# A ring slot in two halves with a gap: weight transfers in 4096 byte elements instead of 8192

## The chip, the cores and the metric

The kernel runs on all 8 cores of one Trainium2 chip. Every core runs the same program on its own copy of the weights and on its own 32 of the 256 positions; no core talks to another. The metric is the device time of the slowest core in microseconds. A core has engines that run on their own: TensorE (PE; its weight loads are PEld), VectorE (DVE), ScalarE (ACT), GpSimd (POOL), and SyncE (SP), which here only issues the transfers; 16 DMA engines carry them out.

## The reference

One decoder layer in float32 with D = 1024, 256 positions and a feed-forward width of 4096. Cut to what matters:

```python
proj = jnp.einsum('bsd,de->bse', x, w_in[l])              # 1024 x 2560
q, k, v, xr, gr = jnp.split(proj, [512, 1024, 1536, 2048], axis=-1)
attn = moba_attention(q, k, v)                            # 8 heads, causal, ALiBi
xr = causal_depthwise_conv(xr, conv_w[l], conv_b[l])      # 4 taps
lru = rg_lru(xr, w_rg[l], b_rg[l], w_ig[l], b_ig[l], lru_lambda[l]) * jax.nn.gelu(gr)
mix = jnp.einsum('bse,ed->bsd', jnp.concatenate([attn, lru], axis=-1), w_out[l])
x = layer_norm(DEEPNORM_ALPHA * x + mix, ln1_g[l], ln1_b[l])
h = jnp.square(jax.nn.relu(jnp.einsum('bsd,df->bsf', x, w_up[l]) + b_up[l]))
h = jnp.einsum('bsf,fd->bsd', h, w_down[l]) + b_down[l]
x = layer_norm(DEEPNORM_ALPHA * x + h, ln2_g[l], ln2_b[l])
```

The weights are w_in (10 MB), w_out (4 MB), w_up and w_down (16 MB each). Every core needs all of them once.

## The kernel before, in words

Each core computes keys, values and the recurrence for every position up to its own, and the rest only for its own 32 positions (`OWN`). The weights are cut on the host into 46 chunks of 1 MB (`N_CHUNKS`), each laid out in HBM as 128 rows of 2048 floats (`CHUNK`), one row for each SBUF partition: chunks 0 to 9 are w_in, 10 to 13 w_out, 14 to 29 w_up, 30 to 45 w_down.

The chunks pass through a ring of 17 slots of 128 x 2048 floats (`ring`, L72). Chunk n goes to slot n % 17 (`slot`, L153). SP issues all loads in order: x (1 MB), chunk 0, small row constants, parameters, chunk 1, the gate weights, and then the rest (L184 to L202). From chunk 17 on it first waits until TensorE is done with the chunk that had the slot (`used`, L160 and L194). The last chunk is loaded in four pieces (L197): its first 1024 columns, and three parts of the rest (`LAST`), so that the matmuls at the end can start on the first of them. The last two slots hold, at the start, the row constants as one stretch of 2560 floats on 4 partitions (`rows`, L77); they are spread over the partitions by matmuls (L252) before chunk 15 may be issued (L192).

TensorE waits for a chunk (`arrived`, L156) and multiplies. A weight chunk is seen through `rearrange` as 2 blocks of 8 k-tiles (`channels`, L257), 4 k-tiles of 512 columns (`own_rows` L303 and `values` L324), 2 k-tiles of 1024 columns (L370 and `down` L411), or 4 groups of 512 columns (`up`, L392). In each case no tile that one matmul reads crosses column 1024. The order of stages on TensorE is: recurrence inputs and keys (L259), gates (L292), keys, queries (L305), values (L325) with scores between them, gate branch (L305), attention (L359), output projection (L372), first LayerNorm, up projection (L394), down projection (L417), last LayerNorm. `keep_busy` (L437) adds transposes whose result is not used behind some of the last down steps. The orders are written out by hand; no scheduler is involved.

Of the kernel before, what the change touches and what calls it, by code (L numbers as in the profile page):

```python
# [23 lines left out]
P = 128  # L24
# [15 lines left out]
LAST = [(0, QW // 2), (QW // 2, QW * 3 // 4), (QW * 3 // 4, QW)]  # L40
CHUNK = 2048
RING = 17
BLK = 64
# [19 lines left out]
def hybrid_layer(nc, xt_d, w_in_d, w_out_d, w_up_d, w_dn_d, gate_d, par_d, rows_d, out_d):  # L63
    with ExitStack() as ctx:
# [6 lines left out]

        ring = sb("ring", [P, RING, CHUNK])  # L72
        xt = sb("xt", [P, KT, SEQ])
        xq = sb("xq", [P, QW])
        par = sb("par", [P, N_PAR])

        rows = ring[0:G, RING - 2:, :].rearrange("p r c -> p (r c)")[:, 0:N_ROWS]  # L77
        ident = sb("ident", [P, P])
# [74 lines left out]
        def slot(n):  # L153
            return ring[:, n % RING, :]

# [26 lines left out]
        def _(sy):  # L182

            sy.dma_start(xt[:, :, :], xt_d).then_inc(xt_in, 16)  # L184
            sy.dma_start(slot(0), w_in_d[0]).then_inc(slot_in[0], 16)
            sy.dma_start(rows, rows_d).then_inc(rows_in, 16)
            sy.dma_start(par[:, :], par_d).then_inc(par_in, 16)
            for n in range(1, N_CHUNKS):
# [6 lines left out]
                if n == N_CHUNKS - 1:  # L195

                    for h, c in enumerate([slice(0, D)] + [slice(D + G * a, D + G * b) for a, b in LAST]):  # L197
                        sy.dma_start(slot(n)[:, c], src[:, c]).then_inc(last_in[h], 16)
                else:
                    sy.dma_start(slot(n), src).then_inc(slot_in[n % RING], 16)  # L200
                if n == 1:
# [47 lines left out]
        def _(pe):  # L249
# [5 lines left out]
            def channels(chunk, j, dst, done):  # L255

                w = slot(chunk).rearrange("p (a k c) -> p a k c", a=2, k=KT)  # L257
                for k in range(KT):
                    i = pe.matmul(dst, w[:, j % 2, k, :], xt[:, k, :], start=k == 0, stop=k == KT - 1)  # L259
                i.then_inc(done, 1)  # L260
# [37 lines left out]
            def own_rows(chunk, dst, done):  # L298

                for k in range(KT):  # L300
                    if k % 4 == 0:
                        pe.wait_ge(*arrived(chunk + k // 4))
                    w = slot(chunk + k // 4).rearrange("p (k c) -> p k c", k=4)  # L303
                    for g in range(G):
                        i = pe.matmul(dst[g * OWN:(g + 1) * OWN, 0:P], xt[:, k, FIRST_OWN:],  # L305
                                      w[:, k % 4, g * P:(g + 1) * P], start=k == 0, stop=k == KT - 1)
                i.then_inc(done, 1)
# [11 lines left out]
            def values(s):  # L319

                for k in range(KT):
                    if s == 0 and k % 4 == 0:
                        pe.wait_ge(*arrived(V0 + k // 4))
                    w = slot(V0 + k // 4).rearrange("p (k c) -> p k c", k=4)  # L324
                    i = pe.matmul(bank[4 + s][:, :], xt[:, k, s * P:(s + 1) * P], w[:, k % 4, :], start=k == 0,  # L325
                                  stop=k == KT - 1)
# [38 lines left out]
            for n, k in enumerate(OUT_TILES):  # L365
                if n % 2 == 0:
                    pe.wait_ge(*arrived(OUT0 + n // 2))
                if n == JT:
                    pe.wait_ge(att_out, 1)
                w = slot(OUT0 + n // 2).rearrange("p (k c) -> p k c", k=2)  # L370
                for g in range(G):
# [17 lines left out]
            def up(u, k):  # L389

                pe.wait_ge(*arrived(UP0 + u * KT + k))
                w = slot(UP0 + u * KT + k).rearrange("p (g c) -> p g c", g=G)  # L392
                for g in range(G):
                    i = pe.matmul(bank[4 + u][g * OWN:(g + 1) * OWN, :], x1_t[:, k % 2, (k // 2) * OWN:(k // 2 + 1) * OWN],  # L394
                                  w[:, g, :], start=k == 0, stop=k == KT - 1)
                i.then_inc(up_used, 1)
# [7 lines left out]
            def down(f):  # L404
# [4 lines left out]
                elif f % 2 == 0:  # L409
                    pe.wait_ge(*arrived(n))  # L410
                w = slot(n)[:, (f % 2) * D:(f % 2 + 1) * D]  # L411
                u, g0, b = f // 16, f // 4 % 4, f % 4
# [354 lines left out]
```

## Time and profile before

| | |
|---|---|
| median of 3 runs | 161.45 us (160.5 to 162.4) |
| profiled execution, its own time | 161.91 us |
| its span, slowest core (0) | 160.2 us |
| spans of the cores | 158.2 to 160.2 us |
| PE busy | 121.1 us (76%) |
| DVE, ACT, POOL busy | 32.2, 29.6, 6.1 us |
| moved by the DMA engines | 49.87 MB in 7649 packets, mean 311 GB/s |
| share of the load and store queue | 92.9% of 16 engines' span |

The span runs from the first to the last instruction of a core, and the time of an execution is somewhat longer. In the page's rows of digits the span is cut into 40 slices of 4 us; a digit is a busy share in tenths. The DMA row is the mean over the core's 16 DMA engines. A packet is what one DMA engine moves for one contiguous element; small packets of a few bytes mark the end of a transfer on each engine. "us to landing" is counted from the issue on SP to the completion. Shares are worked out from the packets' records, which overlap by a few ns, so a share can be a little over 1.

### The profile page before, as it was taken

Reading aid. Unit: us, or ns where it says so; the run is one execution under the profiler, and the core shown is the slowest. Engines: PE = TensorE matmul, PEld = TensorE weight load, DVE = VectorE, ACT = ScalarE, POOL = GpSimd, SP = SyncE. Lnnn points to the kernel's source line nnn. Section 1 sums busy time; section 2 is a strip of 40 time slices with the busy share of each in tenths; the row PEclk is TensorE's granted clock in tenths of the full one; section 3 lists DMA queues with packets and bytes.
Section 4 is the critical chain, followed back from the end, with each engine's and each line's share of the span. In section 5 each row is a group of like instructions: output and inputs, shape, how many; then the busy total and the mean of one; then the engine's idle time right before and its main releaser. Section 6 shows DMA issues by size and latency. Waiting matters only on the chain.

```text
span 160.2 us, 2081 instructions; the slowest of 8 cores (158.2 to 160.2 us)
## 1 busy us (share of the span) xinstructions
PE 121.1 (76%) x897; PEld 64.3 (40%) x897; DVE 32.2 (20%) x89; ACT 29.6 (19%) x56; POOL 6.1 (4%) x22
## 2 busy tenths in 40 slices
PE   0029999999999899999669986668734765669770
PEld 0017868568888643456312220013211211213340
DVE  0007029930020466303320300030000000000023
ACT  3000020320499724244110010000100000000000
POOL 7000700000000000000000000000000000000000
PEclk9999999978999999999968987555775555556885
DMA  4999999999999999999999999999999999999800
GB/s 121 250 318 297 342 350 315 344 348 333 352 358 331 321 354 346 340 340 352 342 338 340 264 321 348 319 327 352 331 338 350 340 352 340 335 342 350 256 28 33
DMA packets 7649, 49.87 MB, mean 311 GB/s; under 512 B 980, under 2 KB 1364, under 8 KB 1748
## 3 DMA queue, kind: packets, MB, share of 16 engines
q1 hardware_dynamic: 7640, 49.74, 92.9%
q8 instruction: 7, 0.11, 0.3%
q14 instruction: 2, 0.02, 0.1%
HBM read 49.60 MB, written 0.13 MB: 310 GB/s over the span
## 4 chain that ended last, share of the span: by engine, by line
DMA 45%; PE 44%; SPq 7%; DVE 2%; issue 1%; ACT 0%
DMA ring<-w_dn_dram 22%; PE bank L259 20%; DMA ring<-w_up_dram 17%; PE bank L325 9%; SPq L200 6%; DMA ring<-w_in_dram 6%; PE bank L252 3%; PE bank L305 2%; PE bank L292 2%; PE bank L372 2%; PE bank L417 2%; PE bank L394 1%; PE bank L359 1%; PE bank L339 1%; PE bank L437 0%
## 5 line engine op out<-in xcount | busy, mean ns | idle before, releaser
L259 PE MATMUL bank<-xt,ring 128*128 128x256 f32 x128 | 33.1, 423 | 11.2 <-DMA ring<-w_in_dram 11.2
L417 PE MATMUL bank<-ring,decay 128*32 128x256 f32 (+2 forms) x272 | 27.3, 538 | 14.1 <-DMA ring<-w_dn_dram 13.9
L259 PEld LDWEIGHTS bank<-xt,ring 128*128 128x128 f32 x128 | 27.2, 215 | 17.1 <-issue 11.1
L394 PE MATMUL bank<-ring,root 128*32 128x512 f32 x128 | 19.7, 756 | 4.6 <-DMA ring<-w_up_dram 4.1
L417 PEld LDWEIGHTS bank<-ring,decay 128*32 128x32 f32 x272 | 9.1, 143 | 30.0 <-DMA ring<-w_dn_dram 21.5
L325 PE MATMUL bank<-ring,xt 128*128 128x512 f32 x32 | 14.2, 595 | 0.0
L394 PEld LDWEIGHTS bank<-ring,root 128*32 128x32 f32 x128 | 3.8, 125 | 18.2 <-DMA ring<-w_up_dram 9.8
L680 DVE BATCH_NORM_STATS2 part_stats<-bank 128x6 f32<-128x256 f32 x1 | 0.4, 432 | 46.8 <-PE bank L417 46.8
L325 PEld LDWEIGHTS bank<-ring,xt 128*128 128x128 f32 x32 | 5.9, 191 | 7.1 <-issue 7.1
L534 ACT ACTIVATE dev<-neg_var,eps 128x1 f32<-128x1 f32 x1 | 0.3, 294 | 42.6 <-DVE neg_var L689 42.6
L532 ACT COPY decay<-bank 128x512 f32<-128x512 f32 x2 | 1.2, 586 | 31.4 <-PE bank L401 31.4
L668 DVE TENSOR_TENSOR gate_r<-bank,spread 128x512 f32<-128x512 f32 x2 | 1.4, 692 | 23.6 <-PE bank L394 23.6
L581 DVE SCALAR_TENSOR_TENSOR xc<-xrp,par,xc 128x256 f32<-128x256 f32 x12 | 5.8, 485 | 0.4
L252 PE MATMUL bank<-ring,spread_w 4*128 4x512 f32 x10 | 4.8, 608 | 0.0
L437 PE MATMUL bank<-ident 128*128 128x128 f32 x21 | 4.4, 337 | 0.0
L475 ACT COPY xrp<-bank 128x256 f32<-128x256 f32 x4 | 1.5, 373 | 14.1 <-PE bank L259 14.1
L437 PEld LDWEIGHTS bank<-ident 128*128 128x128 f32 x21 | 2.6, 160 | 3.6 <-issue 3.6
L597 DVE TENSOR_TENSOR gate_i<-gate_i,xc 128x1024 f32<-128x1024 f32 x1 | 1.2, 1225 | 13.4 <-ACT gate_i L490 13.4
L305 PE MATMUL bank<-ring,xt 128*32 128x128 f32 x128 | 3.9, 274 | 0.0
L305 PEld LDWEIGHTS bank<-ring,xt 128*32 128x32 f32 x128 | 3.4, 110 | 1.1 <-issue 1.1
L372 PE MATMUL bank<-ring,cat 128*32 128x256 f32 x64 | 3.7, 380 | 0.0
L292 PE MATMUL bank<-xc,gate_w 128*128 128x256 f32 x16 | 3.6, 379 | 0.0
(129 smaller groups left out, 80.8 us busy)
## 6 DMA issues: line engine op xcount, KB each, us to landing
ring<-w_up_dram SPq DMA_DIRECT2D x16, 1024.0 KB, 26.0
ring<-w_dn_dram SPq DMA_DIRECT2D x15, 1024.0 KB, 33.6
ring<-w_in_dram SPq DMA_DIRECT2D x10, 1024.0 KB, 21.5
ring<-w_out_dram SPq DMA_DIRECT2D x4, 1024.0 KB, 33.9
xt<-xt_dram SPq DMA_DIRECT2D x1, 1024.0 KB, 6.8
ring<-w_dn_dram SPq DMA_DIRECT2D x1, 512.0 KB, 32.8
prob<-gates_dram SPq DMA_DIRECT2D x1, 256.0 KB, 12.7
ring<-w_dn_dram SPq DMA_DIRECT2D x1, 256.0 KB, 30.6
```

Of the source, the lines that this page charges most:

```text
L200: sy.dma_start(slot(n), src).then_inc(slot_in[n % RING], 16)
L252: pe.matmul(bank[2 + n][:, :], spread_w[:, :], rows[:, 512 * n:512 * (n + 1)], start=True, stop=True).then_inc(spread_ok, 1)
L259: i = pe.matmul(dst, w[:, j % 2, k, :], xt[:, k, :], start=k == 0, stop=k == KT - 1)
L292: i = pe.matmul(bank[(0, 1, 6, 7)[j]][:, n * SEQ:(n + 1) * SEQ], gate_w[:, n, j, :], xc[:, j * SEQ:(j + 1) * SEQ], start=True, stop=True)
L305: i = pe.matmul(dst[g * OWN:(g + 1) * OWN, 0:P], xt[:, k, FIRST_OWN:], w[:, k % 4, g * P:(g + 1) * P], start=k == 0, stop=k == KT - 1)
L325: i = pe.matmul(bank[4 + s][:, :], xt[:, k, s * P:(s + 1) * P], w[:, k % 4, :], start=k == 0, stop=k == KT - 1)
L339: i = pe.matmul(bank[2 + n][g * OWN:(g + 1) * OWN, 0:SEQ], qt[:, h, :], kt[:, h // 2, :], start=True, stop=True)
L372: i = pe.matmul(bank[3][g * OWN:(g + 1) * OWN, 0:QW], cat[:, k, :], w[:, n % 2, g * QW:(g + 1) * QW], start=n == 0, stop=n == KT - 1)
L394: i = pe.matmul(bank[4 + u][g * OWN:(g + 1) * OWN, :], x1_t[:, k % 2, (k // 2) * OWN:(k // 2 + 1) * OWN], w[:, g, :], start=k == 0, stop=k ...
L417: i = pe.matmul(bank[1][g * OWN:(g + 1) * OWN, a:c], h_t[:, u, b, g0 * OWN:(g0 + 1) * OWN], w[:, G * a + g * (c - a):G * a + (g + 1) * (c ...
L437: pe.transpose(bank[7][:, 0:P], ident[:, :], ident[:, :])
L581: V.scalar_tensor_tensor(dst, xrp[:, j, t:t + SEQ], par[:, c:c + 1], bias_t[:, j, :] if t == 0 else dst, ALU.mult, ALU.add).then_inc(conv_ ...
```

## The change

A slot becomes two halves of 1024 floats with 16 floats of unused space behind each (`HALF`, `GAP`). The ring grows from 2048 to 2080 floats for a slot and partition. `slot` gives the two halves without the gaps, and the source is seen in two halves as well (`halves`), so that a partition's row of a 1 MB transfer is two destination stretches of 4096 bytes, 4160 bytes apart. In the source the two are still neighbours. All views of a chunk get the half as a dimension of its own. The pieces of the last chunk have the same sizes as before. The row constants now lie across the last two slots with their gaps, still in one stretch.

```diff
--- before.py
+++ after.py
@@ -39,6 +39,8 @@
 UB = FF // (G * 512)
 LAST = [(0, QW // 2), (QW // 2, QW * 3 // 4), (QW * 3 // 4, QW)]
 CHUNK = 2048
+HALF = CHUNK // 2
+GAP = 16
 RING = 17
 BLK = 64
 WARM = {23: 3, 24: 3, 25: 3, 26: 3, 27: 6, 29: 3}
@@ -69,12 +71,12 @@
             return ctx.enter_context(nc.semaphore(name))
 
 
-        ring = sb("ring", [P, RING, CHUNK])
+        ring = sb("ring", [P, RING, 2, HALF + GAP])
         xt = sb("xt", [P, KT, SEQ])
         xq = sb("xq", [P, QW])
         par = sb("par", [P, N_PAR])
 
-        rows = ring[0:G, RING - 2:, :].rearrange("p r c -> p (r c)")[:, 0:N_ROWS]
+        rows = ring[0:G, RING - 2:, :, :].rearrange("p r h c -> p (r h c)")[:, 0:N_ROWS]
         ident = sb("ident", [P, P])
         mean_w = sb("mean_w", [P, P])
         spread_w = sb("spread_w", [G, P])
@@ -151,7 +153,11 @@
 
 
         def slot(n):
-            return ring[:, n % RING, :]
+            return ring[:, n % RING, :, 0:HALF]
+
+        def halves(src):
+
+            return src.rearrange("p (h c) -> p h c", h=2)
 
         def arrived(n):
 
@@ -182,7 +188,7 @@
         def _(sy):
 
             sy.dma_start(xt[:, :, :], xt_d).then_inc(xt_in, 16)
-            sy.dma_start(slot(0), w_in_d[0]).then_inc(slot_in[0], 16)
+            sy.dma_start(slot(0), halves(w_in_d[0])).then_inc(slot_in[0], 16)
             sy.dma_start(rows, rows_d).then_inc(rows_in, 16)
             sy.dma_start(par[:, :], par_d).then_inc(par_in, 16)
             for n in range(1, N_CHUNKS):
@@ -194,10 +200,11 @@
                     sy.wait_ge(*used(n - RING))
                 if n == N_CHUNKS - 1:
 
-                    for h, c in enumerate([slice(0, D)] + [slice(D + G * a, D + G * b) for a, b in LAST]):
-                        sy.dma_start(slot(n)[:, c], src[:, c]).then_inc(last_in[h], 16)
+                    sy.dma_start(slot(n)[:, 0, :], src[:, 0:D]).then_inc(last_in[0], 16)
+                    for h, (a, b) in enumerate(LAST):
+                        sy.dma_start(slot(n)[:, 1, G * a:G * b], src[:, D + G * a:D + G * b]).then_inc(last_in[1 + h], 16)
                 else:
-                    sy.dma_start(slot(n), src).then_inc(slot_in[n % RING], 16)
+                    sy.dma_start(slot(n), halves(src)).then_inc(slot_in[n % RING], 16)
                 if n == 1:
                     sy.dma_start(gate_c, gate_d).then_inc(gate_in, 16)
             sy.wait_ge(y_ok, 1)
@@ -254,7 +261,7 @@
 
             def channels(chunk, j, dst, done):
 
-                w = slot(chunk).rearrange("p (a k c) -> p a k c", a=2, k=KT)
+                w = slot(chunk).rearrange("p a (k c) -> p a k c", k=KT)
                 for k in range(KT):
                     i = pe.matmul(dst, w[:, j % 2, k, :], xt[:, k, :], start=k == 0, stop=k == KT - 1)
                 i.then_inc(done, 1)
@@ -300,10 +307,10 @@
                 for k in range(KT):
                     if k % 4 == 0:
                         pe.wait_ge(*arrived(chunk + k // 4))
-                    w = slot(chunk + k // 4).rearrange("p (k c) -> p k c", k=4)
+                    w = slot(chunk + k // 4).rearrange("p h (k c) -> p h k c", k=2)
                     for g in range(G):
                         i = pe.matmul(dst[g * OWN:(g + 1) * OWN, 0:P], xt[:, k, FIRST_OWN:],
-                                      w[:, k % 4, g * P:(g + 1) * P], start=k == 0, stop=k == KT - 1)
+                                      w[:, k // 2 % 2, k % 2, g * P:(g + 1) * P], start=k == 0, stop=k == KT - 1)
                 i.then_inc(done, 1)
 
             own_rows(Q0, bank[4], q_ok)
@@ -321,8 +328,8 @@
                 for k in range(KT):
                     if s == 0 and k % 4 == 0:
                         pe.wait_ge(*arrived(V0 + k // 4))
-                    w = slot(V0 + k // 4).rearrange("p (k c) -> p k c", k=4)
-                    i = pe.matmul(bank[4 + s][:, :], xt[:, k, s * P:(s + 1) * P], w[:, k % 4, :], start=k == 0,
+                    w = slot(V0 + k // 4).rearrange("p h (k c) -> p h k c", k=2)
+                    i = pe.matmul(bank[4 + s][:, :], xt[:, k, s * P:(s + 1) * P], w[:, k // 2 % 2, k % 2, :], start=k == 0,
                                   stop=k == KT - 1)
                 i.then_inc(v_ok, 1)
 
@@ -367,7 +374,7 @@
                     pe.wait_ge(*arrived(OUT0 + n // 2))
                 if n == JT:
                     pe.wait_ge(att_out, 1)
-                w = slot(OUT0 + n // 2).rearrange("p (k c) -> p k c", k=2)
+                w = slot(OUT0 + n // 2)
                 for g in range(G):
                     i = pe.matmul(bank[3][g * OWN:(g + 1) * OWN, 0:QW], cat[:, k, :],
                                   w[:, n % 2, g * QW:(g + 1) * QW], start=n == 0, stop=n == KT - 1)
@@ -389,10 +396,10 @@
             def up(u, k):
 
                 pe.wait_ge(*arrived(UP0 + u * KT + k))
-                w = slot(UP0 + u * KT + k).rearrange("p (g c) -> p g c", g=G)
+                w = slot(UP0 + u * KT + k).rearrange("p h (g c) -> p h g c", g=2)
                 for g in range(G):
                     i = pe.matmul(bank[4 + u][g * OWN:(g + 1) * OWN, :], x1_t[:, k % 2, (k // 2) * OWN:(k // 2 + 1) * OWN],
-                                  w[:, g, :], start=k == 0, stop=k == KT - 1)
+                                  w[:, g // 2, g % 2, :], start=k == 0, stop=k == KT - 1)
                 i.then_inc(up_used, 1)
 
             def turn_h(u):
@@ -408,7 +415,7 @@
                     pe.wait_ge(last_in[f % 2], 16)
                 elif f % 2 == 0:
                     pe.wait_ge(*arrived(n))
-                w = slot(n)[:, (f % 2) * D:(f % 2 + 1) * D]
+                w = slot(n)[:, f % 2, :]
                 u, g0, b = f // 16, f // 4 % 4, f % 4
                 for m, (a, c) in enumerate(LAST if last else [(0, QW)]):
                     if m > 0:
```

On SP, the queue that issues the transfers, the order is the same. Before, ring is the ring of slots, and a size is partitions x floats:

```order
L184 DMA xt<-xt_dram 128x2048
L185 DMA ring<-w_in_dram 128x2048
L186 DMA ring<-rows_dram 4x2560
L187 DMA par<-par_dram 128x36
L200 DMA ring<-w_in_dram 128x2048
L202 DMA prob<-gates_dram 128x512
L200 DMA ring<-w_in_dram 128x2048 x8
L200 DMA ring<-w_out_dram 128x2048 x4
L200 DMA ring<-w_up_dram 128x2048 x16
L200 DMA ring<-w_dn_dram 128x2048 x15
L198 DMA ring<-w_dn_dram 128x1024
L198 DMA ring<-w_dn_dram 128x512
```

And with the change:

```order
L190 DMA xt<-xt_dram 128x2048
L191 DMA ring<-w_in_dram 128x2x1024
L192 DMA ring<-rows_dram 4x2560
L193 DMA par<-par_dram 128x36
L207 DMA ring<-w_in_dram 128x2x1024
L209 DMA prob<-gates_dram 128x512
L207 DMA ring<-w_in_dram 128x2x1024 x8
L207 DMA ring<-w_out_dram 128x2x1024 x4
L207 DMA ring<-w_up_dram 128x2x1024 x16
L207 DMA ring<-w_dn_dram 128x2x1024 x15
L203 DMA ring<-w_dn_dram 128x1024
L205 DMA ring<-w_dn_dram 128x512
```

Nothing moved; the 45 whole chunks have a third dimension, the two halves, and x and the pieces of the last chunk have not.

## Rows read from the trace of the kernel before

**Rows 1.** The page, part 2: DMA share in 40 slices, rate, packets.
```profile
DMA  4999999999999999999999999999999999999800
GB/s 121 250 318 297 342 350 315 344 348 333 352 358 331 321 354 346 340 340 352 342 338 340 264 321 348 319 327 352 331 338 350 340 352 340 335 342 350 256 28 33
DMA packets 7649, 49.87 MB, mean 311 GB/s; under 512 B 980, under 2 KB 1364, under 8 KB 1748
```

**Rows 2.** Stretches: PE, PEld, DVE, ACT, POOL busy; PE clock, DMA share, GB/s.
```profile
0.00:70.00 70.00, 58.24 (x283) 40.52 (x283) 23.01 (x60) 23.31 (x44) 6.10 (x22) 0.98 0.96 320
10.00:152.00 142.00, 117.65 (x844) 62.28 (x844) 29.98 (x81) 28.07 (x54) 3.18 (x8) 0.81 0.99 334
40.00:50.00 10.00, 10.00 (x48) 8.81 (x47) 1.23 (x1) 7.63 (x15) 0.00 (x0) 1.00 0.99 350
117.00:152.00 35.00, 23.22 (x194) 8.17 (x194) 0.00 (x0) 0.00 (x0) 0.00 (x0) 0.57 0.98 334
```

**Rows 3.** The chain that ended last, in order: start us, us, what.
```profile
1.24 9.78 DMA ring<-w_in_dram
...
63.17 7.07 PE bank L325 x16
...
77.02 27.48 DMA ring<-w_up_dram
...
116.78 35.27 DMA ring<-w_dn_dram
...
157.57 0.48 DVE y L697
```

**Rows 4.** Waits of PE and SP: who for whom, total us, times, longest.
```profile
PE bank L417 <- DMA ring<-w_dn_dram: 13.9, 13, 2.7
...
PE bank L394 <- DMA ring<-w_up_dram: 4.1, 4, 1.5
...
SPq L200 <- PE bank L325: 15.2, 1, 15.2
```

**Rows 5.** Transfers by line: KB each, us to landing; ns to issue.
```profile
ring<-w_dn_dram SPq DMA_DIRECT2D x15, 1024.0 KB, 33.6
...
L200 SPq DMA_DIRECT2D ring<-w_dn_dram x15: 327/2496/4604, 77.9 to 116.8; - x15
```

**Rows 6.** DMA totals of 20:144, 147.9:150.2, 151.5:152.5, 157.9:160.1 us.
```profile
DMA packets 5738, 41.83 MB, mean 337 GB/s; under 512 B 638, under 2 KB 638, under 8 KB 638
...
q1 hardware_dynamic: 5730, 41.72, 99.2%
...
DMA packets 142, 0.55 MB, mean 240 GB/s; under 512 B 15, under 2 KB 15, under 8 KB 120
...
q1 hardware_dynamic: 142, 0.55, 95.9%
...
DMA packets 73, 0.11 MB, mean 111 GB/s; under 512 B 9, under 2 KB 47, under 8 KB 73
...
q1 hardware_dynamic: 73, 0.11, 29.3%
...
DMA packets 144, 0.13 MB, mean 60 GB/s; under 512 B 16, under 2 KB 144, under 8 KB 144
...
q1 hardware_dynamic: 144, 0.13, 17.3%
```

**Rows 7.** 20 to 148 us on core 4 and core 7, the extremes of eight.
```profile
20.00:148.00 128.00, 106.33 (x793) 53.94 (x795) 27.15 (x64) 27.49 (x52) 0.00 (x0) 0.78 1.00 337
...
20.00:148.00 128.00, 106.54 (x804) 54.92 (x802) 27.15 (x64) 27.49 (x52) 0.53 (x1) 0.80 1.00 339
```

**Rows 8.** The page's head.
```profile
span 160.2 us, 2081 instructions; the slowest of 8 cores (158.2 to 160.2 us)
```

**Rows 9.** Later stretches, columns as in rows 2.
```profile
90.00:100.00 10.00, 7.79 (x60) 1.71 (x52) 1.39 (x2) 0.59 (x1) 0.00 (x0) 0.81 1.00 310
...
120.00:130.00 10.00, 5.80 (x48) 1.78 (x48) 0.00 (x0) 0.00 (x0) 0.00 (x0) 0.50 1.01 345
130.00:140.00 10.00, 6.49 (x56) 2.27 (x60) 0.00 (x0) 0.00 (x0) 0.00 (x0) 0.50 1.00 340
...
153.00:154.00 1.00, 1.00 (x15) 0.50 (x11) 0.00 (x0) 0.00 (x0) 0.00 (x0) 0.81 0.10 37
```

## The prediction, made before the changed kernel was run

> **What bounds the kernel now.** I read the DMA lines of the page first, since 49.87 MB pass in one span of 160.2 us. The reader is to see that after the first slices the 16 DMA engines are marked 9 in every slice up to the 38th, and that the rate there is nearly level between 320 and 350 GB/s [rows 1]. The table by stretches says the same with numbers: from 10 us to 152 us the DMA share is 0.99, and it is 0.99 where TensorE is busy for the whole stretch (40 to 50 us) and 0.98 where it is busy for two thirds of it (117 to 152 us) [rows 2]. The chain of waits then shows which of the two sets the end. Up to 77 us it runs through matmuls, but the transfers never stop under them; from 77.02 us it runs through the w_up transfers (27.48 us) and from 116.78 us through the w_down transfers (35.27 us), up to 152.06 us, and only 3 us of matmuls and 3 us of the last LayerNorm come behind, up to 158.05 us [rows 3]. TensorE waits 13 times for a w_down transfer and 4 times for a w_up transfer [rows 4]. So the stream of weights is the bound: a microsecond more or less in the stream is a microsecond in the end. A slower stream passes on 1:1. A faster one does too as long as TensorE can follow, and it has some 12 us of idle time in its 35 us between 117 and 152 us [rows 2].
>
> Could the ring stop the stream in the first half, where TensorE holds slots? SP's longest wait is one of 15.2 us for the second half of the value projection [rows 4], which ends at 70.24 us [rows 3]; until then chunk 23 cannot be issued. The first 70 us moved 22.4 MB (320 GB/s) [rows 2]; issued by then are x and 23 chunks of 1.05 MB each and 0.3 MB of small things, 25.5 MB. So 3.1 MB, 9 us at 338 GB/s, still lie in the queue: the ring does not stop the stream now, and would not with a stream 4% faster (0.9 MB less in the queue).
>
> **What the change does to the transfers.** 45 transfers of 1 MB (10 w_in, 4 w_out, 16 w_up, 15 w_down) [rows 5] go from 128 elements of 8192 bytes to 256 of 4096. That is 45 x 128 = 5760 more elements, 360 on each of 16 engines. Bytes, addresses in HBM and their order stay: the two halves of a partition's row are neighbours in the source. The last chunk's four transfers, x, the small inputs, all matmuls' shapes and all waits are unchanged.
>
> **What an element costs when nothing holds the engines up.** Two stretches of the trace have engines that run free. At the store of y, 144 packets with 60 GB/s x 2.2 us = 0.131 MB keep the engines busy for 17.3% of 16 x 2.2 us = 6.09 us; at the end of the stream, 73 packets with 0.111 MB take 29.3% of 16 x 1.0 us = 4.69 us [rows 6]. Scaled to the bytes of the first, the second is 5.53 us and 86 packets. So 58 packets more cost 0.56 us: **9.7 ns for a packet**, and (6.09 us - 144 x 9.7 ns) / 0.131 MB = 35.8 ns for a KB (1000 bytes). An 8192 byte element run free is 293 + 10 = 303 ns; as two halves it is 313 ns.
>
> **What an element costs in the stream.** From 20 to 144 us the share is 99.2% of 16 x 124 us = 1968 us of engine time, for 5738 packets of which 5100 are large [rows 6]. Less some 6 us for the small ones that is 385 ns for 8192 bytes: 82 ns, a fifth, are stalls. And they come from what the engines share, not from the engine: all cores run at 337 to 339 GB/s in the long stretch [rows 7], and at the end, when few engines are left, the stalls are gone [rows 6].
>
> **The sum.** Two ends: if a stall is lengthened by nothing and shortened by nothing, 360 x 9.7 ns = **+3.5 us**. If the shared part is what limits, an engine that needs 10 ns longer for itself waits 10 ns less, and the change is **0**. The second end is nearer to the rows, since the same rate stands on eight cores in every long stretch, and an engine on its own would move 8192 B / 303 ns x 16 = 433 GB/s. But the shared part is not equally full at all times, since one stretch of 10 us moves at 310 and another at 350 GB/s with the same share [rows 2, 9], so some of the cost may show; I take a small part of the upper end, about a ninth: +0.4 us. The profiled execution took 161.91 us, of which 1.7 us lie outside its span [rows 8]; the median of the runs shown is 161.45 us, 0.3% lower. From the median: 161.45 + 0.4 = **161.9 us**.
>
> The other parts go at nothing. SP's issue: a DMA that finds room takes 0.33 us to issue, one that finds the queue full 2.5 to 4.6 us [rows 5]; twice 0.33 us stays far below the 3.1 us that 1.05 MB takes at 338 GB/s. If the queue counts elements, it holds fewer transfers ahead: a w_down transfer lands 33.6 us after its issue now [rows 5], and with half of that 17 us are still in hand, so nothing should run dry. The first chunk has its wait exposed, 9.78 us up to 11.02 us [rows 3]: 8 more elements on an engine are 0.08 us, and doubled issue times of the first few at most 0.4 us, in part beside the transfer of x. The gap costs TensorE nothing, as no matmul reads across a half in weight chunks. The tail behind the last arrival is unchanged, and so is the clock of TensorE there: 0.5 between 120 and 140 us, before the warm-up transposes, and 0.81 at the end [rows 9].
>
> **Rivals.**
>
> *Faster: the stream gets a better rate with 4096 byte elements.* Stalls would be shorter because an engine sits at one place of HBM for half as long. For it: a fifth of engine time is stall, and the stream's rate wanders from 310 to 350 GB/s in 10 us stretches, so 350 GB/s is reachable [rows 2, 9]. Against it: nothing in the order of addresses changes. If the long stretches ran at 350 instead of 338 GB/s, 144 us of stream would lose 144 x (1 - 338/350) = 4.9 us: 161.45 - 4.9 = 156.5 us. A third of that is more likely, around 159 us. The Trainium skill (DMA: Bandwidth & Descriptors, the section on the iDMA fabric) gives about 702 GB/s for two cores that share a stack, both loading 1 MiB per DMA in 4 KiB rows; that is 351 GB/s a core against the 338 of this trace with 8 KB elements, and by it the time would be about 156 us.
>
> *Slower by the free-running cost.* The stalls are independent delays, so that every added element adds its 9.7 ns. For it: the stream is 99% busy engines, and nothing shows that an engine waits less when it works more. Against it: the equal rates. It gives 161.45 + 3.5 = 165 us, and passes the 1% from about half of the cost on. A second cause of the same size: a half starts 4160 bytes behind the last one, at multiples of 64 bytes; no row shows a destination like that. The Trainium skill (DMA: Bandwidth & Descriptors, How a descriptor splits into AXI transactions) says that a transaction has to start from a 256 byte boundary, and bytes ahead of the start still cost; if that holds for the write side, an estimate from it is 3 beats in 128 on average, 2.3% of an element's free time.
>
> *Much slower: a stall falls on a packet, not on bytes.* The old kernel has 4096 byte elements in its last chunk. Between 147.9 and 150.2 us, where they make up most of the packets, the engines are 95.9% busy and move 240 GB/s [rows 6]. At 250 GB/s for a full share, 47.2 MB would take 189 us instead of 140 us: a time above 200 us. This is the far end. Those elements skip every second 4096 bytes of the source, which those of the change don't, and this is why I give it little and leave it out of the range; a weak form (one added element in ten stalls by another 82 ns: 360 x 8 ns = 3 us) lies inside.
>
> *The change does not do what it says.* If the hardware already cuts 8192 byte elements, or joins the halves, nothing changes. The page speaks against the first: 7649 - 1748 = 5901 packets have 8 KB or more, which is 46 x 128 plus a few [rows 1]. It would give 161.45 us.
>
> **How the numbers follow.** Within 1% (159.8 to 163.1 us; about what this measurement can tell from no change): 0.43, of which 0.04 for a change without effect. Faster: 0.26. Slower: 0.31, of which 0.25 for the free-running cost or the destination's start, 0.06 for stalls by packet. The range runs from the full faster case, 156.5 us, to the full cost of the slower one with a little of the other, 165.5 us; beyond it lie most of the 0.06 and the ends of the others.
>
> **What would show it.** Packets: some 13,400 in place of 7649, nearly all large ones under 8 KB. The rate from 20 to 144 us: 337 to 339 GB/s if stalls absorb the cost; 330 with the free-running cost; 345 and more in the faster case. Busy time per 4096 byte element: near 193 ns in the first case. The chain must still pass through the same waits, and the 8 us behind the last arrival must be unchanged. I am wrong if the rate of the stream moves by more than 1%, and wrong in the place if the rate is the same and the end moves, by the ring, the first chunk or the clock in the tail.

## The result

The changed kernel takes 163.81 us (median of 4 runs, 162.97 to 164.32) where the one before, in the same series, takes 161.31 us. The ratio is 1.016, with a 95% interval of 1.012 to 1.020: slower by 2.5 us. A second series (label again, below) gives 1.013 (1.010 to 1.017).

The head of the page of after, its rate in 40 slices, its packets and its load queue, the lines that answer to [rows 1, 8]:

```profile
span 162.6 us, 2081 instructions; the slowest of 8 cores (159.7 to 162.6 us)
...
DMA  4999999999999999999999999999999999999910
GB/s 125 253 286 314 341 348 339 342 351 340 354 337 282 311 315 316 350 352 311 348 356 333 357 334 256 313 332 318 357 352 335 343 354 343 340 346 267 244 47 32
DMA packets 13409, 49.87 MB, mean 307 GB/s; under 512 B 980, under 2 KB 1364, under 8 KB 13268
...
q1 hardware_dynamic: 13400, 49.74, 93.4%
```

5760 packets came on top, and all but 141 are under 8 KB: the change did what it says. The DMA digits are as full as before. The rates are not evenly lower. They stand at 337 to 354 GB/s in slices 5 to 12, then fall to 282 to 316 in slices 13 to 16 (49 to 65 us), recover, and fall again to 256 in slice 25 (98 to 102 us).

The table has the mean rate of the eight cores in GB/s by stretch, each mean from the eight rows that the view by stretches gives for it. It is the main evidence of this document:

| us | before | changed | again | planes | pitch | shallow | stream8 | stream4 |
|---|---|---|---|---|---|---|---|---|
| 12 to 48 | 337 | 338 | 333 | 334 | 337 | 338 | 337 | 335 |
| 48 to 68 | 341 | **318** | **318** | **320** | 340 | 340 | 340 | **325** |
| 68 to 86 | 338 | 341 | 337 | 337 | 338 | 337 | 336 | 339 |
| 86 to 96 | 322 | 343 | 337 | 338 | 327 | 328 | 341 | 339 |
| 96 to 116 | 331 | **315** | **320** | **320** | 335 | 334 | 339 | **323** |
| 116 to 144 | 345 | 345 | 339 | 338 | 343 | 341 | 340 | 342 |

The four kernels with 4096 byte elements are the changed one, again, planes and stream4. In the first 36 us of steady stream the changed kernel is level with the one before, though some four in ten of its packets are additional there too (up to 50 us it has 4114, the one before 2379). Against before it then moves (341 - 318) GB/s x 20 us = 0.46 MB less by 68 us, which is 1.4 us; wins 0.2 us back up to 86 us and 0.6 us from 86 to 96 us, where before has a weak stretch of its own; and loses 1.0 us from 96 to 116 us. That is some 1.5 us by 144 us. The rest of the 2.5 us falls behind it, in the last 3 MB and, on the slowest core, in TensorE's tail.

The levels outside the troughs are not the same in all runs. again and planes, with 4096 byte elements, have 333 and 334 GB/s from 12 to 48 us; pitch and shallow, run in the same series with 8192 byte elements, have 337 and 338. From 116 to 144 us it is 339 and 338 against 343 and 341. Together that is some 0.7 us. So the first trace alone would say that the added elements cost nothing outside the troughs, and these say that up to a third of the loss may lie there.

Single rows of the first trough, 52 to 66 us (busy us of PE, PEld, DVE, ACT, POOL with their instructions, granted clock, DMA share, GB/s); the lowest and the highest core of before:

```profile
52.00:66.00 14.00, 13.39 (x123) 7.10 (x122) 8.13 (x15) 8.15 (x15) 0.00 (x0) 1.00 0.99 339
...
52.00:66.00 14.00, 13.39 (x109) 6.67 (x102) 8.81 (x17) 6.92 (x13) 0.00 (x0) 1.00 1.01 349
```

and of after:

```profile
52.00:66.00 14.00, 13.39 (x118) 6.79 (x110) 8.82 (x17) 7.17 (x13) 0.00 (x0) 1.00 0.97 302
...
52.00:66.00 14.00, 13.39 (x102) 6.55 (x95) 8.81 (x17) 6.70 (x13) 0.00 (x0) 1.00 1.00 314
```

TensorE is busy for the same 13.39 us in all of them and the DMA share is full; only the rate is a tenth lower, on every core at once.

The chain of waits of after goes much the same way as in [rows 3] up to the last transfers (start us, us, what):

```profile
1.25 10.37 DMA ring<-w_in_dram
...
62.90 7.06 PE bank L332 x16
...
82.22 23.40 DMA ring<-w_up_dram
...
126.57 23.50 DMA ring<-w_dn_dram
...
153.04 1.47 PE bank L444 x6
154.52 1.54 PE bank L424 x16
...
159.97 0.49 DVE y L704
```

But its last transfer ends at 150.1 us, ahead of the 152.1 us of before, and from there TensorE works without a gap. Its six transposes of `keep_busy` (L444) start at 153.0 us, just as the last chunk but one lands, and the matmuls of that chunk start behind them at 154.5 us. In the kernel before they start at 152.1 us, as soon as it has landed. When the weights are complete is told by the landing of the last piece (first and last start, then us from issue to landing; before first, then after):

```profile
L198 SPq DMA_DIRECT2D ring<-w_dn_dram x4: 2363/2810/5727, 120.5 to 131.5; - x4
...
DMA to landing us min/median/max: 23.2/27.9/32.8
```
```profile
L205 SPq DMA_DIRECT2D ring<-w_dn_dram x3: 1284/1502/2675, 135.3 to 139.3; - x3
...
DMA to landing us min/median/max: 16.7/17.8/20.1
```

The last piece lands at 131.5 + 23.2 = 154.7 us before and at 139.3 + 16.7 = 156.0 us with the change, each on its slowest core: 1.3 us later. The span is 2.4 us longer, so on this core a further 1.1 us falls in TensorE's tail. On the mean of the eight cores the completion events of the two traces put the last piece at 153.3 and 155.2 us, 1.9 us apart, and the mean span grows by 1.9 us too (158.9 to 160.9 us). So the loss of a typical core is in the stream; the slowest core adds a part of its own.

### The profile page after: what moved, and what is told of

Read it like the earlier page. It is cut to its first block, busy times and chain, and to the rows that moved or that the text cites. A ratio compares the mean times of both kernels' runs of the same rounds, so it can differ in the third digit from the quotient of the medians.

```text
span 162.6 us, 2081 instructions; the slowest of 8 cores (159.7 to 162.6 us)
## 1 busy us (share of the span) xinstructions
PE 123.2 (76%) x897; PEld 65.3 (40%) x897; DVE 32.2 (20%) x89; ACT 29.7 (18%) x56; POOL 6.1 (4%) x22
## 4 chain that ended last, share of the span: by engine, by line
PE 46%; DMA 35%; SPq 15%; DVE 2%; issue 1%; ACT 0%
PE bank L266 20%; DMA ring<-w_dn_dram 14%; DMA ring<-w_up_dram 14%; SPq L207 14%; PE bank L332 9%; DMA ring<-w_in_dram 6%; PE bank L424 3%; PE bank L259 3%; PE bank L312 2%; PE bank L379 2%; PE bank L299 2%; PE bank L444 2%; PE bank L401 1%; PE bank L366 1%; PE bank L346 1%
## 5 line engine op out<-in xcount | busy, mean ns | idle before, releaser
L266 PE MATMUL bank<-xt,ring 128*128 128x256 f32 x128 | 32.2, 415 | 11.8 <-DMA ring<-w_in_dram 11.8
L424 PE MATMUL bank<-ring,decay 128*32 128x256 f32 (+2 forms) x272 | 29.1, 571 | 12.1 <-DMA ring<-w_dn_dram 12.1
L266 PEld LDWEIGHTS bank<-xt,ring 128*128 128x128 f32 x128 | 26.6, 210 | 17.4 <-issue 11.7
L444 PE MATMUL bank<-ident 128*128 128x128 f32 x21 | 5.7, 416 | 0.0
L444 PEld LDWEIGHTS bank<-ident 128*128 128x128 f32 x21 | 3.5, 205 | 4.5 <-issue 4.5
## 6 DMA issues: line engine op xcount, KB each, us to landing
ring<-w_dn_dram SPq DMA_DIRECT2D x15, 1024.0 KB, 22.8
ring<-w_dn_dram SPq DMA_DIRECT2D x1, 512.0 KB, 22.1
```

Of the source, the lines that this page charges most:

```text
L424: i = pe.matmul(bank[1][g * OWN:(g + 1) * OWN, a:c], h_t[:, u, b, g0 * OWN:(g0 + 1) * OWN], w[:, G * a + g * (c - a):G * a + (g + 1) * (c ...
L444: pe.transpose(bank[7][:, 0:P], ident[:, :], ident[:, :])
```

## The experiments

Four theories stood at the start. A: each added element costs its engine a few ns, wherever it stands (the second rival of the prediction). B: the halves disturb the stream at fixed places. C: elements that start off a 256 byte boundary in SBUF cost. D: the queue holds fewer transfers and that costs. Theory E came out of the first four runs.

**again**, the changed kernel unchanged.

> The changed kernel once more, for a second profile and more rounds. In the first profile the stream was level with the one before up to 20 MB (48.3 us against 48.4 us) and then lost in three places: 48 to 64 us (282 to 316 GB/s), 96 to 112 us (256 to 332 GB/s) and the last 3 MB. Theory A (each of the 5760 added elements costs its engine 4 to 5 ns, spread evenly): 338 to 334 GB/s again from 20 to 144 us, but dips at other times; ratio 1.010 to 1.018. Theory B (the halves disturb the stream at fixed places): the dips come back in the same slices. Theory C (half start at multiples of 64 bytes) and D (fewer transfers in the queue) say nothing on this run beyond a ratio of 1.012 to 1.020.

Measured: 1.013 (1.010 to 1.017), and the troughs are back in the same stretches of the table, not elsewhere. From 20 to 148 us it runs at 330 to 332 GB/s on its eight cores. This speaks against A in its even form as the whole cause; the level from 12 to 48 us, 333 GB/s, leaves it a small share. It made me look at what is the same at 50 and 98 us.

**planes**

```diff
-        ring = sb("ring", [P, RING, 2, HALF + GAP])
+        ring = sb("ring", [P, 2 * RING * HALF + TAIL])
+        planes = ring[:, 0:2 * RING * HALF].rearrange("p (h r c) -> p h r c", h=2, r=RING)
...
-            return ring[:, n % RING, :, 0:HALF]
+            return planes[:, :, n % RING, :]
```

> 4096 byte elements as in the change, but without a gap: the two halves of a slot lie in two planes of the ring, 69632 bytes apart, so every element starts at a multiple of 4096 bytes from the ring's start. Theory A (cost of an element): as slow as the change, 1.012 to 1.020, 334 GB/s. Theory C (destination starts off a 256 byte boundary cost): the loss goes away, 0.997 to 1.004, 338 GB/s. Theory D (fewer transfers in the queue): as slow as the change.

Here the two halves of a slot lie in two planes of the ring, and every element starts at a multiple of 4096 bytes from the ring's start. Measured: 1.014 (1.011 to 1.018), same troughs. The loss stays with aligned halves, so C falls, and neither the gap nor the 64 byte offsets matter.

**pitch**

```diff
-        ring = sb("ring", [P, RING, CHUNK])
+        ring = sb("ring", [P, RING, CHUNK + 32])
```

> 8192 byte elements as before, with a slot pitch of 8320 bytes as in the change, so that three in four transfers of a ring turn start off a 256 byte boundary. Theory A and D: no change, 0.997 to 1.003. Theory C: slower, by half of the change's loss or more (half as many starts), 1.006 to 1.016.

Measured: 0.999 (0.996 to 1.001). C falls from this side as well.

**shallow**

```diff
                     sy.wait_ge(*used(n - RING))
+                if n >= 7:
+                    sy.wait_ge(*arrived(n - 7))
```

> The kernel before with one more wait on SP: chunk n is issued only when chunk n-7 has landed, so that 7 transfers are in the queue as in the changed kernel (22.8 us from issue to landing) instead of 10 to 14. Elements of 8192 bytes, no gap. Theory A and C: no change, 0.997 to 1.003, landing some 22 us after the issue. Theory D (a shorter queue makes the engines drift apart less or run dry, and costs the stream): 1.008 to 1.018, with rate 334 GB/s or dips.

Measured: 1.000 (0.996 to 1.003). The transfers of w_down land 22.1 us after their issue, against 33.6 us in [rows 5]. First shallow, then the changed kernel:

```profile
ring<-w_dn_dram SPq DMA_DIRECT2D x15, 1024.0 KB, 22.1
```
```profile
ring<-w_dn_dram SPq DMA_DIRECT2D x15, 1024.0 KB, 22.8
```

So the change does shorten the queue, as the prediction thought possible, and a queue of that length costs nothing. D falls.

**Where the troughs stand.** DMA packets from the start up to 50 us in the changed kernel, up to 87 us in the one before, and up to 30.2 us in the kernel quarters (next):

```profile
DMA packets 4114, 15.58 MB, mean 312 GB/s; under 512 B 388, under 2 KB 388, under 8 KB 3981
```
```profile
DMA packets 4106, 28.17 MB, mean 324 GB/s; under 512 B 579, under 2 KB 579, under 8 KB 707
```
```profile
DMA packets 4067, 8.59 MB, mean 284 GB/s; under 512 B 282, under 2 KB 282, under 8 KB 3935
```

4096 packets are 256 on each of the 16 engines. The bytes differ by a factor of three, and the packets are the same, 2 to 3 us ahead of the first trough of each kernel. The changed kernel passes 256, 512 and 768 packets per engine at 50, 97 and 145 us; the one before passes only 256, at 87 us, ahead of its weak stretch of 86 to 96 us. This is theory E. The next runs were made to break it.

**quarters** (elements of 2048 bytes; all uses of a slot get the quarter as a dimension, and the row constants lie in five places of the last plane)

```diff
-        ring = sb("ring", [P, RING, CHUNK])
+        ring = sb("ring", [P, 4, RING, PART])
```

> Elements of 2048 bytes: a slot's four quarters lie in four planes of the ring. 1565 packets per engine in place of 477 (before) and 837 (the change), so 6 multiples of 256, about one in 27 us, the last one at the very end. Theory E: troughs at some 30, 57, 83, 110 and 137 us; 4 to 5 more than before, 4 to 6.5 us, ratio 1.025 to 1.04. Theory A: 1080 added elements per engine of 4 to 5 ns, 4.3 to 5.4 us, ratio 1.027 to 1.034, with a rate that is evenly lower, 326 GB/s in every stretch. The totals do not tell them apart, the places do.

Measured: 1.052 (1.048 to 1.055), 8.4 us, more than either theory gave. Stretches of core 2, columns as above:

```profile
28.00:32.00 4.00, 4.00 (x10) 1.40 (x8) 3.79 (x10) 2.13 (x4) 0.00 (x0) 0.94 0.98 289
32.00:34.00 2.00, 2.00 (x6) 1.59 (x6) 0.55 (x2) 0.59 (x1) 0.00 (x0) 0.50 1.05 262
34.00:56.00 22.00, 21.39 (x163) 17.82 (x162) 3.14 (x3) 14.14 (x27) 0.00 (x0) 0.98 1.01 327
58.00:60.00 2.00, 2.00 (x6) 0.93 (x5) 1.99 (x4) 0.00 (x0) 0.00 (x0) 1.00 0.98 226
60.00:82.00 22.00, 19.01 (x212) 10.29 (x214) 6.97 (x24) 7.92 (x15) 0.00 (x0) 0.96 1.00 317
84.00:86.00 2.00, 2.00 (x24) 0.64 (x20) 0.00 (x0) 0.00 (x0) 0.00 (x0) 1.00 1.00 267
86.00:108.00 22.00, 15.19 (x88) 2.68 (x78) 1.38 (x2) 0.59 (x1) 0.00 (x0) 0.64 1.00 318
110.00:112.00 2.00, 2.00 (x10) 0.50 (x2) 0.37 (x1) 0.00 (x0) 0.00 (x0) 0.50 0.86 215
112.00:134.00 22.00, 12.18 (x117) 4.42 (x120) 1.44 (x4) 0.59 (x1) 0.00 (x0) 0.66 1.01 324
136.00:138.00 2.00, 1.49 (x16) 0.60 (x16) 0.00 (x0) 0.00 (x0) 0.00 (x0) 0.50 0.97 230
```

The reader is to see five holes of 215 to 267 GB/s, 26 us apart, at 32, 58, 84, 110 and 136 us, each 2 to 2.5 us behind a passage of 256 packets per engine (30, 56, 82, 108 and 134 us), with the share full in four of them: the packets take longer. The 22 us between the holes are not level either, and their means of 317 to 327 GB/s, below the 338 of before, could pass for an even cost of the elements. Cut at the passages they show that they are not (the same core):

```profile
22.00:30.00 8.00, 8.00 (x34) 6.03 (x33) 7.50 (x19) 1.33 (x3) 0.00 (x0) 1.00 1.01 331
30.00:46.00 16.00, 16.00 (x63) 12.64 (x62) 2.52 (x8) 6.82 (x14) 0.00 (x0) 0.89 1.00 301
46.00:54.00 8.00, 7.39 (x105) 6.28 (x104) 3.10 (x3) 7.10 (x15) 0.00 (x0) 1.00 1.03 344
56.00:72.00 16.00, 15.91 (x113) 7.59 (x112) 7.34 (x17) 5.94 (x11) 0.00 (x0) 0.99 0.99 298
```

On the mean of the eight cores the 16 us from 30, 56, 82, 108 and 134 us move at 304, 301, 301, 307 and 307 GB/s, and the 8 us from 22, 46, 72, 98 and 124 us at 340, 336, 334, 338 and 329 GB/s. The slow stretch is some 16 us long, the hole is its start, and ahead of the next passage the stream is nearly back. By an estimate each passage costs (338 - 304) GB/s x 16 us = 0.54 MB or 1.6 us, and five of them are 8 us, nearly the whole loss of 8.4 us. The places are E's, and an even cost per element has none. The size of a passage is larger than I had put it.

**tiny**

```diff
             sy.dma_start(par[:, :], par_d).then_inc(par_in, 16)
+            sy.dma_start(tiny[:, :, :], par_d.rearrange("p (a b) -> p a b", b=3)[:, :, 0:2]).then_inc(tiny_in, 16)
```

> The kernel before, elements of 8192 bytes, with one more transfer at the start: 12 elements of 8 bytes for each partition, 97 packets more on each DMA engine, and no bytes to speak of. Theory E (formed on the first four runs: when the queue has passed a multiple of 256 packets per engine, the stream of all cores slows down 3 us later for some 14 us and loses 1 to 1.3 us; before it passes one at 86.7 us, with the change three at 50, 98 and 146 us): the trough at 90 to 104 us is gone and stands at 54 to 68 us, a second one comes at some 147 us; ratio 1.004 to 1.012. Theory A (each element costs 4 to 5 ns wherever it stands): the trough stays at 90 us, ratio 1.003 to 1.006 (97 packets of 9.7 ns at the most).

Measured: 1.022 (1.018 to 1.026), 3.5 us, well over both. Before first (54 to 68, 88 to 104 and 10 to 20 us), then tiny:

```profile
54.00:68.00 14.00, 13.39 (x61) 5.83 (x51) 7.70 (x17) 6.04 (x10) 0.00 (x0) 1.00 0.99 342
88.00:104.00 16.00, 12.41 (x85) 2.42 (x76) 1.39 (x2) 0.59 (x1) 0.00 (x0) 0.76 1.01 315
10.00:20.00 10.00, 8.84 (x28) 7.35 (x29) 2.82 (x17) 0.58 (x2) 2.95 (x8) 1.00 1.00 318
```
```profile
54.00:68.00 14.00, 13.39 (x64) 5.95 (x60) 7.89 (x17) 6.05 (x10) 0.00 (x0) 1.00 1.00 336
88.00:104.00 16.00, 11.69 (x96) 2.97 (x92) 1.39 (x2) 0.58 (x1) 0.00 (x0) 0.83 0.98 336
10.00:20.00 10.00, 8.09 (x27) 6.81 (x28) 2.82 (x17) 0.58 (x2) 0.00 (x0) 1.00 0.96 278
```

The trough at 90 us is gone, as E says, but the new one at 54 to 68 us is hardly one (336 against 342 GB/s; 335 against 343 on the mean of the eight cores). The 8 byte packets themselves cost some 1.1 us: up to 20 us the eight cores move 254 GB/s on the mean against 272 in before, 0.37 MB less. That is near the 0.9 us of 97 packets at 9.7 ns, so here the added packets were not absorbed. From 20 to 144 us the rate is 337 against 338 GB/s, some 0.4 us; the remaining 2 us fall behind the passage of 512, at 144 us. For 8192 byte elements this run supports E by half.

**grouped8** and **long**

```diff
-            for n in range(1, N_CHUNKS):
+            for n, m in list(zip(STARTS, SIZES))[1:]:
...
-                    sy.dma_start(slot(n), src).then_inc(slot_in[n % RING], 16)
+                    sy.dma_start(ring[:, n % RING:n % RING + m, :], w_d[n:n + m].rearrange("m p c -> p m c")).then_inc(slot_in[n % RING], 16)
```

(grouped8, with a ring of 16 slots; in long the source is laid out so that `src.rearrange("p (m c) -> p m c", m=m)` is one stretch for each partition. m is 1, 2 or 4.)

> A control for the next kernel: weights in transfers of 2 and 4 MB (23 in place of 45 whole ones), ring of 16 slots, elements of 8192 bytes. 455 packets per engine. Both theories: a trough near 90 us as before, ratio 0.995 to 1.01 (chunks arrive in coarser steps).

> The same transfers as the control, but each partition's part of a transfer is one element: 16384 bytes in the transfers of 2 MB, 32768 in those of 4 MB. 244 packets per engine up to the end of the stream, so no multiple of 256 is passed in it. Theory E: no trough at 90 us nor elsewhere, 1 to 1.3 us faster than the control, 0.992 to 0.994 of it. Theory A: some 210 elements fewer, 0.9 us, and the trough at 90 us stays. If hardware cuts elements at 8192 bytes or less, the packets show it and the time is the control's.

Measured: 1.026 (1.021 to 1.030) and 1.028 (1.023 to 1.033). Both are slower, and the time of long has no gain over its control. The coarse steps cost more than the small question at stake. TensorE waits for five arrivals in grouped8 for 21.3 us:

```profile
PE bank L420 <- DMA ring<-w_dram: 21.3, 5, 8.0
```

The rate from 20 to 144 us is 330 GB/s in grouped8 and 329 in long, each read on its slowest core, but 333 and 336 on the mean of the eight cores. With 4049 packets in all, long passes 256 per engine nowhere in its stream, and its time is not shorter for it. The stream is 1% faster on the mean, which both A and E gave; since the cost of grouping hides a microsecond easily, these runs decide nothing. One expectation missed: grouped8 passes 256 at some 94 us and has no trough behind it (338 GB/s from 96 to 112 us on the mean, 317 ahead of it, from 86 to 96 us).

**stream8** and **stream4** leave out all computation. From each of before and after, the transfers alone:

```diff
-                    sy.wait_ge(*used(n - RING))
+                    sy.wait_ge(*arrived(n - RING))
```

> Leaves out all computation: the transfers of the kernel before alone, in 8192 byte elements, as in the run beside it. Theory E: one trough at 90 us, 1.5 to 2.5 us faster than the stream in 4096 byte elements, and level with it up to 48 us. Theory A (4 to 5 ns for an element): 1.5 to 2 us faster too, but the gap grows evenly from the start.

> Leaves out all computation: the transfers of the changed kernel alone, in the same order on SP, each slot reused when its transfer 17 places earlier has landed; the output is zeros. Theory E (counts of 256 packets per engine on a queue): the stream has three troughs behind 256, 512 and 768 packets per engine, as in the full kernel, near 50, 98 and 146 us, 1.2 us each. If the troughs come from the engines' work (TensorE at N=512, code loading), they are gone. Time about 153 to 156 us.

Measured in one series: 157.99 us (157.11 to 158.91) and 160.11 us (159.76 to 160.76). The gap of 2.1 us is that of the full kernels with no engine at work, so TensorE, its clock and the slots' release are not needed for it. (Both times are above the 153 to 156 us that were expected.) The table shows the places: level up to 48 us, 340 against 325 GB/s from 48 to 68 us, 339 against 323 from 96 to 116 us, and within 1% in the other stretches. The rows of their slowest cores (busy us of DVE and POOL, clock, share, GB/s), stream8 first:

```profile
52.00:66.00 14.00, 0.00 (x0) 0.00 (x0) 1.00 1.00 336
...
98.00:114.00 16.00, 0.00 (x0) 0.00 (x0) 1.00 1.00 344
```
```profile
52.00:66.00 14.00, 0.00 (x0) 0.00 (x0) 1.00 1.00 321
...
98.00:114.00 16.00, 0.00 (x0) 0.00 (x0) 1.00 1.01 321
```

One expectation missed: stream8 passes 256 at 87 us too and has no trough there (341 GB/s from 86 to 96 us). With tiny and grouped8, this says that 8192 byte elements can pass 256 at little cost or none, and that the weak stretch of before at 90 us needs something else beside the passage.

**twoq** and **twoq4** put a part of the transfers on ScalarE's queue, with 8192 and with 4096 byte elements:

```diff
-            for n in range(1, N_CHUNKS):
+            for n in [1] + list(range(14, TAIL)):
...
+            act.wait_ge(xt_in, 16)
+            for n in range(2, 14):
+                nc.scalar.dma_start(slot(n), source(n)).then_inc(slot_in[n % RING], 16)
...
+            for n in range(TAIL, N_CHUNKS - 1):
+                act.wait_ge(*used(n - RING))
+                nc.scalar.dma_start(slot(n), source(n)).then_inc(slot_in[n % RING], 16)
```

> The kernel before, 8192 byte elements, with the transfers on two queues: ScalarE issues chunks 2 to 13 (once x has landed) and 36 to 45 (after its last copy of the hidden rows), SP the others. 245 packets per engine on SP's queue up to the end of the stream and 225 on ScalarE's, so neither passes 256. Theory E with a count per queue: no trough at 90 us, 0.8 us less, ratio 0.990 to 0.998 if the handing over costs nothing. If the count is per engine over all queues, the trough stays at 90 us and the ratio is 1.00 or more.

> The changed kernel, 4096 byte elements, with the same two queues: 435 packets per engine on SP's queue and 393 on ScalarE's, so each passes 256 once, two in all in place of three. Theory E: one trough fewer than the change, none where the change has its third, in the tail; ratio 1.004 to 1.012 against the change's 1.013 to 1.016. Theory A: as slow as the change.

Measured: 1.019 (1.015 to 1.023) and 1.098 (1.092 to 1.104). As designs both failed. SP's queue ran dry while it waited for slots (from 78 to 82 us in twoq the share is 0.20):

```profile
78.00:82.00 4.00, 4.00 (x11) 1.71 (x9) 0.00 (x0) 0.00 (x0) 0.00 (x0) 1.00 0.20 84
```

so their times say nothing on E. One reading of twoq4 does. Its packets up to 50 us and its row for 52 to 66 us:

```profile
DMA packets 4138, 15.66 MB, mean 313 GB/s; under 512 B 389, under 2 KB 389, under 8 KB 4006
...
q10 hardware_dynamic: 2882, 11.15, 66.3%
q1 hardware_dynamic: 1256, 4.52, 30.3%
```
```profile
52.00:66.00 14.00, 14.00 (x51) 10.76 (x50) 0.68 (x2) 4.04 (x8) 0.00 (x0) 0.79 0.95 285
```

Neither queue is at 4096 packets, their sum is, and the trough stands where the changed kernel has it, with 285 to 309 GB/s over the eight cores. So in this kernel the packets of both queues of an engine count together, and E's form with a count per queue falls.

## Why the prediction was right or wrong

- **The bound.** Right on a typical core: the last piece lands 1.9 us later on the mean of eight, and the mean span is 1.9 us longer. On the slowest core it missed a part. The prediction had what lies behind the last arrival unchanged; there the last piece lands 1.3 us later and the span is 2.4 us longer, as the tail of TensorE, with its transposes, became the chain. stream4 against stream8 shows a gap of 2.1 us without any computation.
- **What an added element costs.** The 9.7 ns of an engine that runs free, got from a store and the end of the loads, is confirmed by the traces' packet records from 20 to 144 us: the median packet of 8192, 4096 and 2048 bytes takes 309, 159 and 84 ns, 9 ns and 36.6 ns per 1000 bytes. Its absorption in the stream is nearly right between the troughs: 338 against 337 GB/s from 12 to 48 us and 345 in both from 116 to 144 us in the first trace, but 1% less than pitch and shallow in again and planes. Over the whole stream it is not: a 4096 byte element takes (99.6% of 16 x 124 us, less 6 us) / 10095 = 195 ns, where 193 ns was the sign of absorption.
- **The sum.** Wrong. It took +0.4 us and "within 1%" as likeliest, and 2.5 us were measured (1.2 to 2.0% slower). By its own sign it was wrong as well: the rate of the stream moved by 1.2%, from 338 to 334 GB/s on the mean of eight cores from 20 to 144 us. The step that failed is the choice between its two ends: it weighed absorbed against not absorbed, both spread evenly over the stream, and most of the loss is neither. It comes in stretches of some 15 to 20 us behind each 256 packets per engine, 1.4 and 1.0 us against before in the middle of the stream. That the range's upper end of 165.5 us held the time is luck, since it was put there for another mechanism.
- **The slower rivals.** The free-running cost had the sign and nearly the size: 3.5 us for 2.5 measured, and for quarters, three times the added elements, 10.5 us for 8.4. The sizes alone would not exclude it. The places do: little or nothing is lost up to 48 us, and quarters moves at 340 GB/s just ahead of its first passage. Its second cause, destinations at multiples of 64 bytes, is excluded by planes and pitch. The rule of the Trainium skill on 256 byte boundaries (DMA: Bandwidth & Descriptors, How a descriptor splits into AXI transactions) that stood beside it shows no cost on the write side here, with a ratio of 0.999 in pitch. The much slower case did not come.
- **The faster rival.** Did not come: 334 GB/s from 20 to 148 us on the median core against 338. The Trainium skill's figure (DMA: Bandwidth & Descriptors, the section on the iDMA fabric) of about 702 GB/s for two cores with 4 KiB rows, 351 a core, is not reached here with all eight at work, also not in stream4, where no stretch of the table is above 342.
- **SP, the queue, the ring.** Right: 22.8 us from issue to landing, and shallow shows that such a queue costs nothing.
- **A sign that was passed over.** Before had a stretch of 264 and 321 GB/s at 88 to 96 us [rows 1]. The prediction took such stretches as a shared part that is not equally full at all times. It was worth asking what had just happened there.

What stays open is what happens at 256 packets. All runs were taken with a record of the chip's activity, so it could not be told apart whether the DMA engines themselves or the recording of their packets slows the stream. In before and in the changed kernel all eight cores pass the count within some 1.5 us, so it is not shown either whether a core's own count matters or that of the others. The third passage of the changed kernel, at 145 us, lies so near the end that no trough of its own can be read. Why the same passage costs 1.6 us with 2048 byte elements, 0.8 to 1.4 us with 4096 (both against a level of 338 GB/s) and next to nothing with 8192 in stream8, tiny and grouped8 is open too. No version beat the kernel before.

## What to carry to other kernels

In a stream that a part shared by the cores seems to bound, judge a change of element size by the rate in several stretches and on all cores, not by one mean: here the cost of an element was mostly absorbed, and most of the loss sat in stretches of their own. Halving 8192 byte elements cost 1.3 to 1.6% of this kernel and quartering them 5.2%, and neither the alignment of the pieces nor a queue of 7 transfers in place of 10 cost anything. Running the transfers alone, with each element size, settled that no compute engine is needed for the loss. And where a slow stretch follows an event, cut the windows at the event: in quarters, windows laid around the holes made the rest look evenly slow. A chain of waits that ends in TensorE's work does not say when the last transfer landed; read the landing itself.

## What the runs showed of the hardware

- When the 16 DMA engines of a core have moved 256 packets each, the stream slows 2 to 3 us later on all cores: 318 in place of 341 GB/s over 20 us with 4096 byte elements, and with 2048 byte elements 301 to 307 GB/s over 16 us, with holes of 215 to 267 GB/s at its start. It comes back at 512 packets (315 GB/s), and five times in quarters; in twoq4 the packets of both queues count together. With 8192 byte elements three kernels have it (before, pitch and shallow, 322 to 328 GB/s from 86 to 96 us) and three have not. Whether it is there when nothing is recorded is not shown.
- Most packets of the stream take one fixed time, 309, 159 or 84 ns for 8192, 4096 or 2048 bytes, which is 9 ns for the packet and 36.6 ns per 1000 bytes; the others are stalled. In a trough the fixed time stays and the stalls grow: in the changed kernel 17% of the packets of 4096 bytes are held up by more than 8 ns from 30 to 48 us, by 189 ns on the mean, and 21% from 52 to 66 us, by 244 ns.
- A shorter queue (22 in place of 33 us from issue to landing) and destinations off 256 byte boundaries left the rate at 337 to 339 GB/s on every core of shallow and pitch from 20 to 148 us.
- Very small packets were not absorbed: 97 packets of 8 bytes or less on each engine took some 1.1 us of stream in the first 20 us (mean of eight cores), against 0.9 us at 9.7 ns each.
